# A two-layer hybrid decoder step on eight cores: a new transfer model for the order of work, eight weight tiles cast on load, and four smaller edits

## The edit

- The scheduler's model of transfers is new: two queues that share the bandwidth (0.55 to the SyncE queue while both are busy, at 0.88 of the total each), advanced in time with the engines, in place of one finish time for each queue worked out at issue. The costs of a GpSimd operation and of its transfer issue, the latency and the bandwidth in the model change too.
- `RE1`: in the first stage of the second layer, eight of the sixteen feed-forward tiles (8, 10, ..., 22) are loaded from float32 with a cast, as the first layer's are, and stored as images there. The background makes the other 15, five in each of the stages S = 1 to 3.
- The first norm of a stage writes its bf16 copy with one more VectorE operation, from the same input as the float32 result, ahead of it; before, ScalarE or VectorE cast the float32 result.
- In the sample part of the mixer, three masking operations go from VectorE to GpSimd.
- Pieces of the first feed-forward product: in the stage with sample tokens two of 320 columns instead of 512 and 128; 256-column pieces only for the first tile of a stage, not for the first two.
- `NXB`, `NACC`, `LN1LATE`, `LN2LATE` and `RE0` are set so that they change nothing.

```diff
+NXT = [(0, 0, 2), (0, 1, 3), (1, 0, 3), (1, 1, 3), (2, 1, 0)]
+RE0 = ()
+RE1 = (8, 10, 12, 14, 16, 18, 20, 22)
+SHARE = 0.55
+MIXED = 0.88
...
     def pool(self, fn, reads=(), writes=(), n=64):
-        return self.add("pool", fn, reads, writes, cost=800.0 + 2.3 * n, lat=60.0)
+        return self.add("pool", fn, reads, writes, cost=(500.0 + 160.0 * n) if n <= 8 else 800.0 + 2.3 * n, lat=60.0)
 
     def dma(self, q, out, in_, reads=(), writes=(), dkey=None, nbytes=65536, **kw):
-        cost = 1300.0 if q == "pool" else 70.0
+        cost = 900.0 if q == "pool" else 70.0
         return self.add(q, I("dma_start", out=out, in_=in_, **kw), reads, writes, dkey=(q, dkey), cost=cost,
-                        lat=3000.0, nbytes=nbytes)
+                        lat=2500.0, nbytes=nbytes)
...
-        chan = {"sp": 0.0, "pool": 0.0}
+        dq = {"sp": collections.deque(), "pool": collections.deque()}
+        share = {"sp": SHARE, "pool": 1.0 - SHARE}
+        clock = [0.0]
+        landing = []
...
+        def step(limit):
+
+            t = clock[0]
+            act = [c for c in dq if dq[c] and dq[c][0][2] <= t]
+            wait = [dq[c][0][2] for c in dq if dq[c] and dq[c][0][2] > t]
+            end = min(wait + [limit])
+            if not act:
+                clock[0] = end
+                return end < limit
+            rate = {c: (share[c] * MIXED if len(act) > 1 else 1.0) for c in act}
+            first = min(act, key=lambda c: dq[c][0][1] / rate[c])
+            dt = dq[first][0][1] / rate[first]
...
+            clock[0] = t + dt
+            o = dq[first].popleft()[0]
+            o.fin = t + dt + o.lat
+            landing.append(o)
+            return True
...
-            fin = end + o.lat
-            if o.dkey is not None:
-                q = "pool" if be == "pool" else "sp"
-                p = "sp" if q == "pool" else "pool"
-                s = max(end, chan[q])
-                d = o.nbytes / 330.0
-                both = min(max(0.0, chan[p] - s), d)
-                chan[q] = s + d + both
-                chan[p] += both
-                fin = chan[q] + o.lat
-            o.fin = fin
...
+            if o.dkey is not None:
+                dq["pool" if be == "pool" else "sp"].append([o, o.nbytes / 345.0, end])
+                o.fin = end
+            else:
+                o.fin = end + o.lat
+                release(o)
...
@@ w_load
-            if S == 0 and l == 0:
-                gate = []
-                first = None
-                for src, o, m in reversed(parts):
-                    second = o > 0
-                    op = P.dma("pool", slot.ap(o, [[n, 8], [1, m]]), src, gate, slot.k() + (k2 if second else []),
-                               dkey=(kind, i, second), nbytes=128 * 8 * m * 4.8)
-                    if first is not None:
-                        op.deps.remove(first)
-                    first = op
-                P.dma("sp", img, slot.c(0, 8 * n), slot.k() + k2, [("wc", gi)], dkey=("st" + kind, i), nbytes=nb)
+            late = l == 0 and ti in RE0
+            if S == 0 and (l == 0 or ti in RE1) or S == 1 and late:
+                for src, o, m in parts:
+                    P.dma("pool", slot.ap(o, [[n, 8], [1, m]]), src, [], slot.k() + k2, dkey=(kind, i, False), nbytes=128 * 8 * m * 4.8)
+                if not (S == 0 and late):
+                    P.dma("sp", img, slot.c(0, 8 * n), slot.k() + k2, [("wc", gi)], dkey=("st" + kind, i), nbytes=nb)
             else:
                 P.dma("sp", slot.c(0, 8 * n), img, [("wc", gi), ("wc2", gi)], slot.k() + k2, dkey=(kind, i, False), nbytes=nb)
...
@@ emit_M, sample part
-                    P.dve(I("tensor_tensor", sb.ap(0, [[256, 4], [64, 4], [1, 64]]), S0c.ap(rd * 256, [[64, 4], [0, 4], [1, 64]]),
+                    P.pool(I("tensor_tensor", sb.ap(0, [[256, 4], [64, 4], [1, 64]]), S0c.ap(rd * 256, [[64, 4], [0, 4], [1, 64]]),
...
-                    P.dve(I("memset", qs.c(0, 512), 0.0), (), qs.k(), 512)
+                    P.pool(I("memset", qs.c(0, 512), 0.0), (), qs.k(), 512)
...
-                        P.dve(I("tensor_tensor", km.ap(0, [[128, 4], [1, 128]]), ketm.ap(c * 128, [[0, 4], [1, 128]]),
+                        P.pool(I("tensor_tensor", km.ap(0, [[128, 4], [1, 128]]), ketm.ap(c * 128, [[0, 4], [1, 128]]),
...
@@ emit_F
-            TT = [(0, 512)] + ([(512, 128)] if has_s else [])
+            TT = [(0, 320), (320, 320)] if has_s else [(0, 512)]
...
@@ ln
+                cb = castbs[c % NCB]
+                direct = which == 0 and not last
+                if direct:
+                    P.dve(I("scalar_tensor_tensor", cb.c(0, 1024), a.c(0, 1024), f.c(14, 1), lng.c(1024, 1024), ALU.mult, ALU.add),
+                          a.k() + f.k() + lng.k(), cb.k(), 1024)
                 P.dve(I("scalar_tensor_tensor", a.c(0, 1024), a.c(0, 1024), f.c(14, 1), lng.c(1024, 1024), ALU.mult, ALU.add),
-                      a.k() + f.k() + lng.k(), a.k(), 1024)
+                      a.k() + f.k() + lng.k(), a.k(), 1024).adj = -LN1LATE if direct else 0.0
                 if last:
                     return
-                cb = castbs[c % NCB]
-                evac(cb.c(0, 1024), a.c(0, 1024), a.k(), cb.k(), 1024)
+                if not direct:
+                    evac(cb.c(0, 1024), a.c(0, 1024), a.k(), cb.k(), 1024)
...
-                        for (t0, n) in (TH if half == 0 else TT):
+                        for (t0, n) in (TH if half == 0 and g == 0 else TT):
...
-                        if l == 0 and S > 0 and c == 1:
-                            P.all[-1].writes += (("pg", S, half, ch),)
-                            P.lw[("pg", S, half, ch)] = P.all[-1]
-                            nxt = (S - 1) * 8 + half * 2 + ch
-                            if nxt < 23:
-                                w_next(nxt, ("pg", S, half, ch))
+                        if l == 0 and S > 0 and (half, ch, c) in NXT:
+                            g = ("pg", S, half, ch, c)
+                            P.all[-1].writes += (g,)
+                            P.lw[g] = P.all[-1]
+                            nxt = (S - 1) * len(NXT) + NXT.index((half, ch, c))
+                            todo = [t for t in range(23) if t not in RE1]
+                            if nxt < len(todo):
+                                w_next(todo[nxt], g)
```

More of the change, by code:

```diff
@@ L1 @@
 import os
+import collections
 import numpy as np
@@ L27 @@
 NCB = 2
+NXB = 2
+NACC = 6
+LN2LATE = 0.0
+LN1LATE = 0.0
+NXT = [(0, 0, 2), (0, 1, 3), (1, 0, 3), (1, 1, 3), (2, 1, 0)]
+RE0 = ()
+RE1 = (8, 10, 12, 14, 16, 18, 20, 22)
 NSR = 2
 WCOLS = 4224
+SHARE = 0.55
+MIXED = 0.88
 LEAD = {"sp": 45000.0, "pool": 60000.0}
@@ L190, in schedule, with release @@
         done = 0
-        prog, prog_op, prog_t = 0.0, None, 0.0
+        prog = 0.0
         held = []
-        while done < n:
+        def step(limit):
[9 more added lines that the diff above has]
+            dt = dq[first][0][1] / rate[first]
+            if t + dt > end:
+                for c in act:
+                    dq[c][0][1] -= (end - t) * rate[c]
+                clock[0] = end
+                return end < limit
+            for c in act:
+                dq[c][0][1] -= dt * rate[c]
+            clock[0] = t + dt
[3 more added lines that the diff above has]
+            return True
+        def release(o):
+            for s in o.succ:
+                s.ready = max(s.ready, o.fin)
+                s.left -= 1
+                if s.left == 0:
+                    put(s)
+        while done < n or landing or dq["sp"] or dq["pool"]:
             be, bt = None, 1e18
@@ L199, in schedule @@
                         be, bt = e, t
+            while clock[0] < bt and (dq["sp"] or dq["pool"]):
+                if landing and min(o.fin for o in landing) <= clock[0]:
+                    break
+                if not step(min(bt, min([o.fin for o in landing], default=1e18))):
+                    break
+            if landing:
+                o = min(landing, key=lambda o: o.fin)
+                if o.fin <= bt:
+                    landing.remove(o)
+                    release(o)
+                    continue
             if be is None:
+                if dq["sp"] or dq["pool"]:
+                    continue
                 held.sort(key=lambda o: (o.key, o.seq))
@@ L204, in schedule @@
                 continue
+            clock[0] = max(clock[0], bt) if not (dq["sp"] or dq["pool"]) else clock[0]
             best, bk = None, None
@@ L261, in schedule @@
                         h.deps.append(o)
-                    h.ready = max(h.ready, fin)
+                    h.ready = max(h.ready, o.fin)
                     put(h)
[L264 to L268, removed]
         self.est = max(free.values())
@@ L445, in build_program @@
         NTX = 640
-        xbMs = [mk("xbM%d" % i, 8 * (512, NTX)[i == SMP % 2], BF16) for i in range(2)]
```

(31 more changed lines are left out.)

## The program it belongs to

```python
def decoder_layer(x, hist_a, s0, hist_c, p):
    mix, ... = token_mixers(x, ...)      # x @ w_in (1024 x 2576), four mixers, @ w_out (1024 x 1024)
    x = layer_norm(ALPHA * x + mix, ln1_g, ln1_b)
    h = jnp.square(jax.nn.relu(x @ w_ff1)) @ w_ff2      # 1024 x 4096, 4096 x 1024
    x = layer_norm(ALPHA * x + h, ln2_g, ln2_b)
    return x, new_a, new_s, new_c, v_rows
```

## Where the time went without the edit

| | before |
|---|---|
| time, median of 3 runs (lowest to highest) | 1809.24 us (1793.16 to 1809.54) |
| time of the profiled execution | 1807.47 us |
| its span, slowest core (fastest core) | 1805.8 us (1772.7 us) |
| TensorE / VectorE / ScalarE / GpSimd busy | 1601.4 / 913.6 / 793.2 / 130.2 us |
| moved by the transfer engines | 306.14 MB, of it 51.84 MB through the GpSimd queue |
| image tile from DRAM to the ring, issue to landing | 126 transfers, median 6.0 us |
| `w_ff` tile with a cast to the ring, issue to landing | 14 transfers, median 29.7 us |
| `w_ff` tile with a cast, DRAM to DRAM, issue to landing | 16 transfers, median 27.0 us |
| chain of waits: TensorE / transfers / issue / VectorE / ScalarE | 70 / 14 / 5 / 4 / 3% of the span |

### Its profile

The page is one execution under the profiler, slowest core; times in us unless marked ns, Lnnn a source line. Parts: engine busy times, 40 slices in busy tenths (PEclk is TensorE's granted clock), DMA queues, the critical chain, the costliest instruction groups (busy, mean ns, idle before and its releaser), DMA issues.

```text
span 1805.8 us, 29105 instructions; the slowest of 8 cores (1772.7 to 1805.8 us)
## 1 busy us (share of the span) xinstructions
PE 1601.4 (89%) x9559; PEld 877.4 (49%) x9714; DVE 913.6 (51%) x2072; ACT 793.2 (44%) x1483; POOL 130.2 (7%) x151
## 2 busy tenths in 40 slices
PE   5689969879998789998879989999999989996995
PEld 2346535444454365554535454556555465552542
DVE  4456432573545554546424573356675754348223
ACT  4254253443364342465425563465337552263423
POOL 1101100010001010000100100000000100001000
PEclk9799979978888899999999999999999999998998
DMA  9999997948997739797598944644453522434342
GB/s 184 217 188 208 230 203 174 228 141 165 178 213 160 182 87 182 163 222 216 124 198 221 235 156 164 216 161 158 148 187 131 191 87 102 137 110 163 118 142 91
DMA packets 107540, 306.14 MB, mean 170 GB/s; under 512 B 15600, under 2 KB 68208, under 8 KB 83184
## 3 DMA queue, kind: packets, MB, share of 16 engines
q1 hardware_dynamic: 58944, 252.43, 42.9%
q0 software_dynamic: 48448, 51.84, 24.2%
HBM read 307.89 MB, written 76.48 MB: 213 GB/s over the span
## 4 chain that ended last, share of the span: by engine, by line
PE 70%; DMA 14%; issue 5%; DVE 4%; ACT 3%; another core or an unknown queue 2%; POOL 1%; SPq 0%; DVEq 0%; ACTq 0%; POOLq 0%
PE pst L36 70%; DMA s_fr<-w_ff 4%; DVE s_acc L36 2%; DMA xb<-s_castb 2%; DMA scr<-dwst 2%; DMA s_mr<-wc 2%; DMA s_ymix<-xb 1%; DMA wc<-s_mr 1%; DVE scr L36 1%; DMA s_mr<-w_in 1%; DMA x<-s_acc 1%; DMA s_fr<-wc 1%; DVE s_fst L36 1%; DMA wc<-s_fr 1%
## 5 line engine op out<-in xcount | busy, mean ns | idle before, releaser
L36 PE MATMUL pst<-s_xbF,s_fr 128*128 128x512 bf16 (+2 forms) x3023 | 513.7, 326 | 36.4 <-DVE scr L36 11.0
L36 PE MATMUL pst<-s_fr,s_hbuf 128*128 128x512 bf16 x2058 | 474.7, 385 | 12.0 <-ACT s_hbuf L36 7.0
L36 PEld LDWEIGHTS pst<-s_xbF,s_fr 128*128 128x128 bf16 x3072 | 286.2, 101 | 238.2 <-issue 66.7
L36 DVE SCALAR_TENSOR_TENSOR s_acc<-s_acc,pst 128x512 f32<-128x512 f32 x340 | 232.7, 685 | 321.4 <-PE pst L36 315.6
L36 PEld LDWEIGHTS pst<-s_fr,s_hbuf 128*128 128x128 bf16 x2112 | 206.3, 99 | 251.6 <-issue 41.1
L36 ACT ACTIVATE s_sring<-pst 128x512 f32<-128x512 f32 (+2 forms) x292 | 145.9, 500 | 313.9 <-PE pst L36 302.1
L36 PE MATMUL pst<-s_xbM,s_mr 128*128 128x512 bf16 (+3 forms) x1250 | 242.9, 354 | 21.1 <-DMA s_mr<-wc 10.7
L36 ACT ACTIVATE scr<-pst 128x512 f32<-128x512 f32 (+9 forms) x254 | 115.3, 465 | 253.0 <-PE pst L36 226.1
L36 ACT ACTIVATE s_hbuf<-s_sring 128x512 bf16<-128x512 f32 (+2 forms) x310 | 162.0, 523 | 51.8 <-DVE s_sring L36 23.6
L36 DVE SCALAR_TENSOR_TENSOR s_acc<-s_acc,s_fst,s_lng 128x1024 f32<-128x1024 f32 x136 | 173.5, 1280 | 10.4 <-POOL s_fst L36 8.4
L36 PEld LDWEIGHTS pst<-s_xbM,s_mr 128*128 128x128 bf16 (+1 forms) x1280 | 110.0, 99 | 134.9 <-issue 38.5
(11 more groups left out here) (129 smaller groups left out, 1159.6 us busy)
## 6 DMA issues: line engine op xcount, KB each, us to landing
s_fr<-wc SPq DMA_DIRECT2D x126, 1024.0 KB, 6.0
s_mr<-wc SPq DMA_DIRECT2D x28, 1024.0 KB, 8.2
wc<-s_fr SPq DMA_DIRECT2D x18, 1024.0 KB, 12.9
wc<-w_ff POOLq DMA_DIRECT2D x16, 1024.0 KB, 27.0
s_fr<-w_ff POOLq DMA_DIRECT2D x14, 1024.0 KB, 29.7
x<-s_acc SPq DMA_DIRECT2D x17, 512.0 KB, 12.3
s_acc<-x SPq DMA_DIRECT2D x17, 512.0 KB, 4.4
s_acc<-xp SPq DMA_DIRECT2D x16, 512.0 KB, 10.8
```

Source lines behind the costliest of these rows:

```text
L36: return lambda e: getattr(e, name)(*a, **k)
```

## Expected

The prediction took TensorE to bound the kernel, 1601.4 of 1805.8 us busy. Its terms, 14 + 8 + 7 + 7 - 2 = 34 us, took 1809 to 1775 us, between 1735 and 1815 us 8 times in 10.

## On the chip

Faster: a run takes 1.2% less time than it did.

| | before | after |
|---|---|---|
| time, median of 16 runs | 1807.3 us | 1787.19 us |
| ratio, 95% interval | | 0.9884, 0.9859 to 0.9910 |
| span of the profiled execution, slowest core | 1805.8 us | 1788.0 us |
| mean of the eight cores' spans | 1787.3 us | 1772.8 us |
| TensorE busy, slowest core | 1601.4 us | 1606.1 us |

What follows compares the result with a forecast made beforehand.

Steps and rivals of the forecast that it cites:

- TensorE bounds the kernel, and the first layer's later stages are the weakest: Whole kernel: TensorE busy 1601.4 of 1805.8 us; first layer at 250 to 460 us busy 178.05 of 210, clock 0.84.
- The casts are worth 22 us, 14 of waits and 8 of the clock: First layer's later stages: five background casts each instead of eight, with new queue order, save 14 us waits, 8 us clock.
- The 14 us: Saving taken from TensorE's waits for the activations (13.0 us) and for the mixer weights (10.7 us).
- The clock's part: 8 us, estimated from granted clocks of 0.84 in the first layer's later stages against 1.00 in the second layer.
- The norm's copy 7 us: Path from norm to transposes, where TensorE waited 15.1 us: the norm's own bf16 copy removes one operation, saving 7 us.
- the pieces 7 us: Matmul pieces: some 256 merged pairs save 19 ns each, 5 us; 320-column pieces save 2 us more.
- the masks 2 us lost: Masks on GpSimd instead of VectorE: worth nothing or 2 us lost; the sum takes 2 us lost.
- Slower, if the cast tiles come too late in the second layer: eight waits of 6 us: Second layer's first stage: eight waits of some 6 us eat the gain, about 1825 us; slower by over 1%: 0.12.
- The forecast of 29.7 us to landing: Weight tiles cast on load land a median 29.7 us after issue, while a ring slot gives about 24 us.

## Afterwards

### Why the prediction was right in direction and too large in size

The forecast was 1775 us, and 1787 us was measured.

**The main cause.** The kernel became 1.2% faster because fewer background casts of the second layer's weights run in the first layer's later stages, and because they start early enough not to run across the boundaries between these stages. The kernel before with nothing but the change's casts (fifteen in the background, none started in the last quarter of a stage, and eight tiles cast on load in the second layer) took 0.9883 of the time before; the whole change took 0.9884. The changed kernel with the old casts took 1.0091. Place and number both count: the fifteen casts started later gave 0.9994, all 23 started earlier 0.9953. The smaller number comes with the eight loads in its stead; the two were not separated. At the worst boundary the stretch from the last norm of one stage to the first norm of the next fell from 57.4 to 38.6 us.

**"TensorE bounds the kernel, and the first layer's later stages are the weakest": right.** As means of the eight cores, TensorE is busy for 1598 us against 1600 before and idle for 175 against 187, so the gain came mostly from waits. All of it came ahead of the second layer: 28 us were saved there, most at the boundaries, and 13 us were lost behind it.

**"The casts are worth 22 us, 14 of waits and 8 of the clock": right in size, right in cause, too vague in place.** The casts alone gave 1.17%, 21 us of the 1799.23 us that the kernel before took beside it. The 14 us were to come from the waits for the activations and the mixer weights; in the changed kernel these two fell by 11 us, from 17.7 to 6.4 (means of the cores). In part the agreement is luck, for the sum left out the price in the second layer, whose time from the first norm to the end grew by 8 us with the casts alone (737.9 to 745.5). The prediction spread the gain over a lower transfer load in whole stages, five casts in place of eight. The runs show that it matters where the casts lie: at a boundary they cost most, and crowded into the middle of a stage they cost there (stages S1 and S3 grew by 7 and 8 us with all 23 casts started earlier). The trace of the kernel before had this: two casts issued 14 and 7 us ahead of a boundary, the second of which landed 24 us into it, and the store of `x` at 18.2 us just there, where the changed kernel has 4.6. The clock's part is plausible and not shown by itself: over that boundary the granted clock was 0.91 before and 1.00 after, on core 3, and over the whole kernel it was 0.953 before and 0.958 with the casts alone (means of the cores), an estimate of 9 us on TensorE's 1600; but the fifteen casts started later had 0.958 too, and gained nothing. The Trainium skill, page "DMA: Bandwidth & Descriptors", section "SWDGE vs HWDGE vs iDMA", says that the software and hardware queues feed different internal queues of each transfer engine, and that the engine goes round between them. The landing times fit that, for transfers of the SyncE queue were slower while a cast of the GpSimd queue was in flight (18.2 us against 4.6); how an engine goes round between its queues no run here shows.

**"The norm's copy 7 us, the pieces 7 us, the masks 2 us lost: 12 us": the step that failed.** The pieces did locally what was said. TensorE's busy time in the first feed-forward product fell by 8 us on core 3 (352.2 + 134.4 + 39.7 = 526.3 us before, 312.5 + 126.4 + 73.5 + 5.7 = 518.1 after), where 7 were forecast. The norm's copy did less: the wait for it fell by 4 us in the changed kernel (15.2 to 11.5, means of the cores), where 7 were forecast. The masks take 2127 ns on GpSimd where VectorE took 1203. But on the time, the three alone measured 0.9974 with an interval from 0.9945 to 1.0002: about 5 us, perhaps none. With the casts of the change under the old transfer model, they took the ratio from 0.9883 to 0.9939, with intervals that overlap, and so gave nothing there either. New waits took the saving back: with the three edits alone the boundary of the first two stages grew by 10 us, behind a VectorE result that came 9.2 us late, and the time from the first norm of the second layer to the end grew by 5 us (737.9 to 743.0). The scheduler finds a new order after any edit, and which of the three brought which wait was not separated. TensorE time saved was counted as time saved at the end. This term is most of the difference between the 34 us that were forecast and the 20 us that were measured.

**The new transfer model had no term of its own, and is not the source.** With the old casts, the changed kernel with the new model took 1.0091, and the three small edits under the old model 0.9974: there the new order costs. With the new casts the old model took 0.9939 and the new one 0.9884 (their intervals just meet): there it gives, mostly at the boundary of the first two stages (40.1 us against 28.2), where the old order has the 9.2 us wait for VectorE. Why the new order avoids it was not taken apart.

**"Slower, if the cast tiles come too late in the second layer: eight waits of 6 us": did not happen.** In the changed kernel these eight tiles landed in a median 12.0 us in that stage, and TensorE waited 0.7 us for them on core 3. The forecast of 29.7 us to landing came from the first stage, where the transfer engines were 0.98 busy on core 3; in the second layer's first stage they were 0.46 busy before and 0.82 after. Some price is there: the feed-forward stretch of that stage grew from 146.8 to 151.2 us, and to 153.2 with the casts of the change alone, where TensorE waited 6.7 us for these tiles on core 3.

### What to carry to other kernels

Background transfers belong where nothing waits for a transfer: look at the boundary between two stages first, at the landing times of the transfers that hold its buffers, and at what was issued on other queues one landing time earlier. Moving the work earlier alone only helps as long as the queue drains (0.9953 here); work that can be folded into a load that is needed anyway, in a stage with transfer time to spare, does not have to be in the background at all. With a list scheduler that reorders everything, an edit of a few us is not to be added to a sum by its local saving; here three such edits, forecast at 12 us, gave 5 or none.

### What the runs showed of the hardware

The time from issue to landing depended on the neighbours more than had been expected. The same cast of a 1 MB weight tile into the ring took a median 29.7 us in the kernel before, whose casts on load all stand in the first stage, and 12.0 us in the first stage of the second layer after the change; and the same 512 KB store at the boundary into the sample stage took a median 4.6 to 7.3 us in the four kernels without a background cast in flight there, and 8.4 to 18.2 us in the four with such casts (core 3). The casts are dear in transfer time: the GpSimd queue held 24.2% of the 16 engines' 1805.8 us in the kernel before, 437 us, and of its 51.84 MB nearly all are 46 tiles of 1 MB, so a tile takes up to 9.5 us of all sixteen engines, an estimate from these numbers.
